# Third mixer's projections as one 512-column and one 256-column matmul per step, with the halves added on VectorE and the norm row multiplied on GpSimd

## The chip, the cores and the metric

The kernel runs on one core of a Trainium2 chip. The metric is device time in microseconds (us); less is better. Below, PE is TensorE (matmuls), DVE is VectorE, ACT is ScalarE, POOL is GpSimd, and SP is the queue that issues the weight loads. PSUM is the memory that PE writes its sums into (eight banks of 512 fp32 columns), SBUF the one that holds everything else.

## The reference

The whole network has four mixers and two feed-forward blocks in a row, for 256 tokens of width 1024. The change is in the third mixer, an mLSTM. Its beginning is this (cut):

```python
x_in, z = jnp.split(h @ w_in, 2, axis=-1)          # h: 256 x 1024, normed; x_in and z: 256 x 2048 each
x_pad = jnp.pad(x_in, ((0, 0), (ML_CONV - 1, 0), (0, 0)))
conv = sum(x_pad[:, tap:tap + S] * conv_w[tap] for tap in range(ML_CONV))      # 4 taps along the tokens
x_conv = jax.nn.silu(conv + conv_b)
q, k, v = headwise(x_conv, w_q), headwise(x_conv, w_k), headwise(x_in, w_v)
gates = jnp.concatenate([q, k, v], axis=-1) @ w_if + b_if
...
return ((hn + skip * x_conv) * jax.nn.silu(z)) @ w_out
```

The factor 1/rms of the norm is one number per token. It commutes with the projection, so the kernel projects first and multiplies by the row of these factors (`Rm`) afterwards.

## The kernel before

**Units.** Weights come from memory in units of 128 x 1024 (one output chunk of 128 channels, or one part of an output matrix). A unit passes four queues: SP loads it into one of 3 `raw` buffers; ACT copies it to a rounded high part `wh` (the split, L1240); DVE makes the low part `wl = raw - wh` (L1784); PE uses both. `wh` and `wl` are rings of 6. ACT and DVE work 4 units ahead of PE: `ahead(u)` on either engine treats unit u + 4.

**A projection.** The activations `hxa` are split likewise, into a high and a low half of 256 columns each that lie side by side. `project` (L545 to L547) adds three products in PSUM for each of 8 steps of the depth: wh x high, wh x low, wl x high, 256 columns each, all into the same 256 columns of a bank. The feed-forward blocks use another form, `both_parts` (L755 to L760): wh times both halves at once, 512 columns, and wl times the high half, 256 columns. The two halves of the bank must then be added by someone.

**The third mixer's first stage** goes over 16 chunks x0 to x15, with four gate chunks z among them. The order of units is x0, x1, x2, z14, z15, x3 to x15, z0, z1 (and later z2 to z13). In iteration c, PE projects x(c) and then does `chunk(c - 3)`: small matmuls of older chunks with the convolved `xconv` and with `xpad` (L860, L868, L875). DVE's iteration c is: the low part of unit x(c + 4), `take` (L1832: PSUM times `Rm` into `xpad`), and the convolution of chunk c (L2212, then three of L2214, all in the one buffer `cacc`). ACT's iteration c is: the split for x(c + 4), silu of chunk c - 1 into `xconv` (L1553), the copy `mq` of what chunk(c - 3) made (L1565), for every fourth chunk two copies `mvt` (L1569), and `skipx` (L1573). DVE subtracts a mean from `mvt` later (`centre`, L2177). Every queue is worked off strictly in the order in which it is written; semaphores join them.

**Buffers.** `xpad` has 4 slots; x(c) goes to PSUM bank 4 + c % 3, so PE may start x(c) only when x(c - 3) has been taken (`proj_taken`). PE does not start chunk(0) before z15 has been taken, since chunk uses its bank.

**After the stage** PE goes on to the scores (L905, L908) as soon as `mq` of chunk 15 is there, then to the sums of the gates (L928), and the rest of the mixer follows.

Of the kernel before, what the change touches and what calls it, by code (L numbers as in the profile page):

```python
# [141 lines left out]

Z_BEFORE = [(4, 5), (6, 8), (9, 10), (11, 14)]
# [47 lines left out]
def build(nc, xT, x_d, memT, mem_d, stream, cols_d, ident_d, causal_d, bias_d, swamask_d, rope_d, sel_d, bd_d, mlw_d,  # L191
          gsel_d, gatew_d, w1_d, w2_d, rows_d, out):
    with ExitStack() as ctx:
# [138 lines left out]
        zhi = place("zhi", F + 8192, [P, 8, T])  # L332
        zpre = place("zpre", F + 16384, [P, 2, T])
# [79 lines left out]
        gsel_landed = sem("gsel_landed")  # L413
# [124 lines left out]
        def _(pe):  # L538
# [341 lines left out]
            for c in range(ML_CH + 3):  # L880
                if c < ML_CH:
                    project(PM["x", c], hxa, 48 if c == 0 else None)
                elif c < ML_CH + 2:
                    project(PM["z", c - ML_CH], hxa)
                if c == 2:
                    project(PM["z", Z_EARLY[0]], hxa)
                    rrow(ROW_ML, 0)
                    project(PM["z", Z_EARLY[1]], hxa)
# [342 lines left out]
        def _(act):  # L1231
# [297 lines left out]

            for c in range(ML_CH + 3):  # L1530
                if c < ML_CH:
                    if c == 0:
                        for t in range(2):
                            act.wait_ge(xg_ready, 2 * t + 2)
                            square(Q_ML, t, src=xg)
                        act.wait_ge(ms_ready, 1)
                        for t in range(2):
                            e = act.activation(std2[:, Q_ML, t:t + 1], ssq[:, Q_ML, t:t + 1], ACT.Sqrt,
                                               bias=eps[:, 1:2], scale=ms[:, t:t + 1])
                        e.then_inc(std2_ready, 1)  # L1540
# [9 lines left out]
                if 1 <= c <= ML_CH:  # L1550

                    act.wait_ge(conv_ready, c)
                    act.activation(xconv[:, c - 1, :], cacc[:], ACT.Silu, bias=col("mlconvb", c - 1))\  # L1553
                        .then_inc(xconv_ready, 1)
# [223 lines left out]
        def _(dve):  # L1778
# [402 lines left out]
            for b in range(4):  # L2181
                dve.memset(xpad[:, b, 0:3], 0.0)
            for c in range(ML_CH + 4):
                if c < ML_CH:
                    xp = xpad[:, c % 4, :]
                    ch = PM["x", c]
                    if c == 0:
                        invert2(Q_FINAL1)
                        dve.scalar_tensor_tensor(out=ms[:], in0=rt2[:, Q_FINAL1, :], scalar=1.0 / D,
                                                 in1=rt2[:, Q_FINAL1, :], op0=ALU.mult, op1=ALU.mult)\  # L2190
                            .then_inc(ms_ready, 1)
                        invert2(Q_ML)
                        link(dve.tensor_tensor(rml[:], rt2[:, Q_FINAL1, :], rt2[:, Q_ML, :], ALU.mult))
                        diagonal(rml)
                        for k in range(3):
                            ahead(PM["x", k].u)
                        rows(ROW_ML, 0, Rm)
                        for k in range(3):
                            take_from(PM["x", k].u, PM["x", k].bank, xpad[:, k, 3:T + 3], Rm)
                        take(PM["z", Z_EARLY[0]], z_of(Z_EARLY[0]), Rm)  # L2200
                    elif c >= 3:
                        ahead(ch.u)

                        if c >= 4:
                            dve.wait_ge(v_done, c - 3)
                        take_from(ch.u, ch.bank, xp[:, 3:T + 3], Rm)
                    dve.wait_ge(proj_taken, ch.n + 1)
                    if c == 6:
                        centre(0)
                    if c >= 1:  # L2210
                        dve.wait_ge(xconv_ready, c)
                    link(dve.tensor_scalar(cacc[:], xp[:, 0:T], col("mlconv", c), None, ALU.mult))  # L2212
                    for tap in (1, 2, 3):
                        e = dve.scalar_tensor_tensor(out=cacc[:], in0=xp[:, tap:tap + T],  # L2214
                                                     scalar=col("mlconv", ML_CH * tap + c), in1=cacc[:],
                                                     op0=ALU.mult, op1=ALU.add)
                        if tap < 3:
                            link(e)
                    e.then_inc(conv_ready, 1)
                    if c == 0:  # L2220
                        take(PM["z", Z_EARLY[1]], z_of(Z_EARLY[1]), Rm)
                    if c < 2:
                        ahead(PM["z", Z_EARLY[c]].u)
# [389 lines left out]
        def _(pool):  # L2613
# [23 lines left out]
            pool.dma_start(gsel[:], gsel_d).then_inc(gsel_landed, 16)  # L2637

# [242 lines left out]
```

## Time and profile before

| | us |
|---|---|
| median of 3 runs | 933.03 (932.85 to 933.27) |
| the profiled execution | 932.55 |
| its span, first to last instruction | 930.8 |
| PE busy | 919.2 (99%) |
| DVE busy | 696.1 (75%) |
| ACT busy | 548.5 (59%) |
| POOL busy | 85.2 (9%) |

The time of the profiled execution exceeds its span by 1.75 us, and lies 0.48 us under the median. Shares of busy time are means over all stages. Matmuls overlap, so a busy PE says that something was in the array, not what limits it; the distance between starts is its pace.

### The profile page before, as it was taken

Reading aid. Unit: us, or ns where it says so; the run is one execution under the profiler, and the core shown is the slowest. Engines: PE = TensorE matmul, PEld = TensorE weight load, DVE = VectorE, ACT = ScalarE, POOL = GpSimd, SP = SyncE. Lnnn points to the kernel's source line nnn. Section 1 sums busy time; section 2 is a strip of 40 time slices with the busy share of each in tenths; the row PEclk is TensorE's granted clock in tenths of the full one; section 3 lists DMA queues with packets and bytes.
Section 4 is the critical chain, followed back from the end, with each engine's and each line's share of the span. In section 5 each row is a group of like instructions: output and inputs, shape, how many; then the busy total and the mean of one; then the engine's idle time right before and its main releaser. Section 6 shows DMA issues by size and latency. Waiting matters only on the chain.

```text
span 930.8 us, 16812 instructions
## 1 busy us (share of the span) xinstructions
PE 919.2 (99%) x6163; PEld 812.9 (87%) x6163; DVE 696.1 (75%) x1250; ACT 548.5 (59%) x965; POOL 85.2 (9%) x105
## 2 busy tenths in 40 slices
PE   8999999999999999999999999999999999999997
PEld 8999888888888987888888888999889789999985
DVE  4978678767666778677766777998687887678875
ACT  5654466545455677655545546765554845477783
POOL 0000011111110000100000000000011005622300
PEclk9999999999999999999999999999999999999999
DMA  8564557665655332666655553443231675423312
GB/s 316 215 205 163 199 177 243 221 215 199 208 201 191 108 119 90 230 226 227 214 190 181 190 190 117 166 154 131 80 107 48 204 286 190 142 88 103 122 42 91
DMA packets 43726, 157.94 MB, mean 170 GB/s; under 512 B 5464, under 2 KB 6248, under 8 KB 42896
## 3 DMA queue, kind: packets, MB, share of 16 engines
q1 hardware_dynamic: 41520, 147.79, 46.3%
q0 software_dynamic: 1856, 8.58, 2.5%
q8 instruction: 41, 0.67, 0.3%
q10 hardware_dynamic: 288, 0.72, 0.2%
q14 instruction: 21, 0.17, 0.1%
HBM read 155.63 MB, written 1.05 MB: 168 GB/s over the span
## 4 chain that ended last, share of the span: by engine, by line
PE 89%; DVE 5%; ACT 4%; DMA 2%; issue 1%; SPq 0%; ACTq 0%; DVEq 0%
PE ps L760 15%; PE ps L545 8%; PE ps L758 8%; PE ps L546 8%; PE ps L547 8%; PE ps L600 7%; PE ps L604 7%; PE ps L602 7%; PE ps L755 2%; PE ps L1154 2%; DMA raw<-stream_dram 2%; PE ps L1103 1%; PE ps L1129 1%; PE ps L756 1%; ACT wh L1240 1%
## 5 line engine op out<-in xcount | busy, mean ns | idle before, releaser
L1784 DVE TENSOR_TENSOR wl<-raw,wh 128x1024 fp32r<-128x1024 f32 x270 | 331.6, 1234 | 97.8 <-ACT wh L1408 48.9
L1240 ACT ACTIVATE wh<-raw 128x1024 fp32r<-128x1024 f32 x174 | 182.3, 1058 | 94.1 <-DMA raw<-stream_dram 83.9
L760 PE MATMUL ps<-hxa,wh 128*128 128x512 f32 x616 | 219.3, 396 | 0.0
L545 PE MATMUL ps<-hxa,wh 128*128 128x256 f32 x672 | 196.6, 293 | 1.8 <-DVE hxa L1795 0.9
L546 PE MATMUL ps<-hxa,wh 128*128 128x256 f32 x672 | 189.9, 283 | 0.0
L547 PE MATMUL ps<-hxa,wl 128*128 128x256 f32 x672 | 189.8, 283 | 0.0
L758 PE MATMUL ps<-hxa,wl 128*128 128x256 f32 x616 | 171.9, 279 | 0.0
L545 PEld LDWEIGHTS ps<-hxa,wh 128*128 128x128 f32 x672 | 128.3, 191 | 11.4 <-issue 7.5
L760 PEld LDWEIGHTS ps<-hxa,wh 128*128 128x128 f32 x616 | 115.6, 188 | 23.8
L1408 ACT ACTIVATE wh<-raw 128x1024 fp32r<-128x1024 f32 x96 | 101.5, 1058 | 57.1 <-PE ps L760 23.8
L546 PEld LDWEIGHTS ps<-hxa,wh 128*128 128x128 f32 x672 | 128.6, 191 | 0.1
L547 PEld LDWEIGHTS ps<-hxa,wl 128*128 128x128 f32 x672 | 128.5, 191 | 0.0
L600 PE MATMUL ps<-wh,y 128*128 128x512 f32 x320 | 126.2, 394 | 0.7 <-DVE y L1865 0.4
L604 PE MATMUL ps<-wl,y 128*128 128x512 f32 x320 | 124.7, 390 | 0.0
L602 PE MATMUL ps<-wh,y 128*128 128x512 f32 x320 | 124.6, 389 | 0.0
L758 PEld LDWEIGHTS ps<-hxa,wl 128*128 128x128 f32 x616 | 116.1, 189 | 3.9
L600 PEld LDWEIGHTS ps<-wh,y 128*128 128x128 f32 x320 | 60.1, 188 | 14.9 <-DVE y L1865 1.9
L604 PEld LDWEIGHTS ps<-wl,y 128*128 128x128 f32 x320 | 60.1, 188 | 12.8
L602 PEld LDWEIGHTS ps<-wh,y 128*128 128x128 f32 x320 | 60.1, 188 | 12.2
L1420 ACT ACTIVATE f_c<-ps 128x512 f32<-128x512 f32 x44 | 26.1, 593 | 49.0 <-PE ps L760 49.0
L755 PE MATMUL ps<-hxa,wh 128*128 128x512 f32 x88 | 34.9, 398 | 0.0
L1673 ACT ACTIVATE nprob<-ps,nmax 128x128 f32<-128x128 f32 (+1 forms) x64 | 26.1, 444 | 6.2 <-DVE nmax L2455 6.2
(370 smaller groups left out, 1346.4 us busy)
## 6 DMA issues: line engine op xcount, KB each, us to landing
raw<-stream_dram SPq DMA_DIRECT2D x271, 512.0 KB, 4.1
biasm<-bias_dram POOLq DMA_DIRECT2D x12, 192.0 KB, 4.3
w<-w_dram POOLq DMA_DIRECT2D x1, 2048.0 KB, 10.6
mlw<-mlw_dram POOLq DMA_DIRECT2D x1, 1056.0 KB, 6.5
x<-x_dram SPq DMA_DIRECT2D x1, 1024.0 KB, 7.8
mem<-memT_dram SPq DMA_DIRECT2D x1, 1024.0 KB, 8.4
memx<-mem_dram SPq DMA_DIRECT2D x1, 1024.0 KB, 6.1
grow<-rows_dram POOLq DMA_DIRECT2D x2, 512.0 KB, 3.8
```

What stands on the lines that cost most here:

```text
L545: pe.matmul(o, wh[:, w_s, w_cols], act[hi], start=start, stop=False, skip_group_check=True)
L546: pe.matmul(o, wh[:, w_s, w_cols], act[lo], start=False, stop=False, skip_group_check=True)
L547: return pe.matmul(o, wl[:, w_s, w_cols], act[hi], start=False, stop=stop, skip_group_check=True)
L600: pe.matmul(o, y[:, yk, 0, tok], wh[:, s % RING, wc], start=first, stop=False, skip_group_check=True)
L602: pe.matmul(o, y[:, yk, 1, tok], wh[:, s % RING, wc], start=False, stop=False, skip_group_check=True)
L604: mm = pe.matmul(o, y[:, yk, 0, tok], wl[:, s % RING, wc], start=False, stop=last, skip_group_check=True)
L755: pe.matmul(o, wh[:, s % RING, wc], hx[:, k, :, :], start=True, stop=False, skip_group_check=True)
L758: pe.matmul(o[:, 0:T], wl[:, s % RING, wc], hx[:, k, 0, :], start=False, stop=False, skip_group_check=True)
L760: return pe.matmul(o, wh[:, s % RING, wc], hx[:, k, :, :], start=False, stop=(k == KC - 1), skip_group_check=True)
L1240: act.activation(wh[:, v % RING, :], raw[:, v % RAW, :], ACT.Copy).then_inc(wh_ready, 1)
L1408: act.activation(wh[:, v % RING, :], raw[:, v % RAW, :], ACT.Copy).then_inc(wh_ready, 1)
L1784: dve.tensor_tensor(wl[:, s % RING, :], raw[:, s % RAW, :], wh[:, s % RING, :].bitcast(F32), ALU.subtract).then_inc(wl_ready, 1)
```

## The change

All 20 projections of this stage (x0 to x15, z14, z15, z0, z1) take the form of the feed-forward blocks, `both_parts`. A unit has 16 matmuls where it had 24. The sum of the two halves is made by two engines: ACT copies the second half from PSUM to `tlo` (`copy_half`, two slots), DVE adds the first half to it (`add_halves`, in the place of `take`). POOL then multiplies the result by `Rm` in place (a loop over 20 entries, new on POOL), and counts it in `x_scaled`. The convolution of chunk c waits for `x_scaled`, and is moved: DVE does the convolution of chunk c - 1 in iteration c (`convolve`), behind the addition of x(c). At the start DVE does z15's addition behind convolution 0, and the two low parts of x5 and x6 ahead of convolution 1. On ACT, silu moves to the end of an iteration from c = 3 on (`silu_conv`), behind `skipx`.

```diff
@@ PE @@
+            def project_both(c, hx, first=None):
+                if c.free:
+                    pe.wait_ge(proj_taken, c.free)
+                weights(c.u)
+                for k in range(KC):
+                    if first is not None:
+                        pe.wait_ge(lo_ready, first + k + 1)
+                    mm = both_parts(c.u, c.bank, hx, k)
+                mm.then_inc(unit_done, 1)
...
-                    project(PM["x", c], hxa, 48 if c == 0 else None)
+                    project_both(PM["x", c], hxa, 48 if c == 0 else None)
...
@@ ACT @@
+            def silu_conv(c):
+                if 1 <= c <= ML_CH:
+                    act.wait_ge(conv_ready, c)
+                    act.activation(xconv[:, c - 1, :], cacc[:], ACT.Silu, bias=col("mlconvb", c - 1))\
+                        .then_inc(xconv_ready, 1)
+            def copy_half(e):
+                i = SCALED[e]
+                if i > 2:
+                    act.wait_ge(proj_taken, PM[SUMMED[i - 3]].n + 1)
+                act.wait_ge(unit_done, PM[e].u + 1)
+                act.activation(tlo[:, i % 2, :], ps[:, PM[e].bank, T:2 * T], ACT.Copy).then_inc(half_copied, 1)
...
                     elif c >= 3:
                         ahead(PM["x", c].u)
+                        copy_half(("x", c))
...
-                if 1 <= c <= ML_CH:
-                    act.wait_ge(conv_ready, c)
-                    act.activation(xconv[:, c - 1, :], cacc[:], ACT.Silu, bias=col("mlconvb", c - 1))\
-                        .then_inc(xconv_ready, 1)
...
                     act.activation(skipx[:, b, :], xconv[:, b, :], ACT.Copy, scale=col("skip", b))\
                         .then_inc(skip_ready, 1)
+                    silu_conv(c)
@@ DVE @@
+            def add_halves(e, dst):
+                i = SCALED[e]
+                dve.wait_ge(half_copied, i)
+                dve.tensor_tensor(dst, ps[:, PM[e].bank, 0:T], tlo[:, i % 2, :], ALU.add).then_inc(proj_taken, 1)
...
+                    convolve(0)
+                    add_halves(("z", Z_EARLY[1]), z_of(Z_EARLY[1]))
+                    for e in Z_EARLY:
+                        ahead(PM["z", e].u)
+                    convolve(1)
+                elif 3 <= c < ML_CH:
+                    ahead(PM["x", c].u)
+                    if c >= 4:
+                        dve.wait_ge(v_done, c - 3)
+                    add_halves(("x", c), xpad[:, c % 4, 3:T + 3])
                 if c >= 7 and (c - 3) % 4 == 3:
                     centre((c - 3) // 4)
+                if 3 <= c < ML_CH + 1:
+                    convolve(c - 1)
+                if c == 6:
+                    centre(0)
@@ POOL @@
+            pool.wait_ge(rrow_ready, ROW_ML + 1)
+            for kind, c in SUMMED:
+                pool.wait_ge(proj_taken, PM[kind, c].n + 1)
+                v = xpad[:, c % 4, 3:T + 3] if kind == "x" else z_of(c)
+                nc.gpsimd.tensor_tensor(v, v, Rm[:], ALU.mult).then_inc(x_scaled, 1)
```

How the queues stand now, at two places. First ACT from the silu of chunk 1 on, before (the `wh` rows are the splits for x7 and x8, one per iteration; the last row is the silu of chunk 3):

```order
L1553 ACTIVATE xconv<-cacc,cols 128x256 [waits conv_ready]
L1240 ACTIVATE wh<-raw 128x1024 [waits landed2,unit_done]
L1553 ACTIVATE xconv<-cacc,cols 128x256 [waits conv_ready]
L1565 ACTIVATE mq<-ps 128x256 [waits qk_ready]
L1573 ACTIVATE skipx<-xconv,cols 128x256
L1240 ACTIVATE wh<-raw 128x1024 [waits landed0,unit_done]
L1553 ACTIVATE xconv<-cacc,cols 128x256 [waits conv_ready]
```

And the same place now, again from the silu of chunk 1 (the `wh` rows are again x7 and x8, `tlo` is the new copy of the second half of x3 and x4):

```order
L1551 ACTIVATE xconv<-cacc,cols 128x256 [waits conv_ready]
L1256 ACTIVATE wh<-raw 128x1024 [waits landed2,unit_done]
L1561 ACTIVATE tlo<-ps 128x256 [waits unit_done,proj_taken]
L1604 ACTIVATE mq<-ps 128x256 [waits qk_ready,x1_ready]
L1612 ACTIVATE skipx<-xconv,cols 128x256
L1551 ACTIVATE xconv<-cacc,cols 128x256 [waits conv_ready]
L1256 ACTIVATE wh<-raw 128x1024 [waits landed0,unit_done]
L1561 ACTIVATE tlo<-ps 128x256 [waits unit_done,proj_taken]
```

The silu of chunk 2 stood behind the split for x7, with `mq` and `skipx` between it and the split for x8; now it stands directly ahead of the split for x8.

Second, DVE from the convolution of chunk 2 on, before (the `wl` rows are the low parts of x7 and x8):

```order
L2212 TENSOR_SCALAR cacc<-xpad,cols 128x256 [waits xconv_ready,proj_taken]
L2214 SCALAR_TENSOR_TENSOR cacc<-xpad,cols,cacc 128x256 [waits dve_chain] x3
L1784 TENSOR_TENSOR wl<-raw,wh 128x1024 [waits wh_ready]
L1832 TENSOR_TENSOR xpad<-ps,Rm 128x256 [waits unit_done]
L2212 TENSOR_SCALAR cacc<-xpad,cols 128x256 [waits xconv_ready,proj_taken]
L2214 SCALAR_TENSOR_TENSOR cacc<-xpad,cols,cacc 128x256 [waits dve_chain] x3
L1784 TENSOR_TENSOR wl<-raw,wh 128x1024 [waits wh_ready]
```

And now (the `wl` rows are again x7 and x8; the convolution between them is that of chunk 2):

```order
L1827 TENSOR_TENSOR wl<-raw,wh 128x1024 [waits wh_ready]
L1892 TENSOR_TENSOR xpad<-ps,tlo 128x256 [waits half_copied]
L2238 TENSOR_SCALAR cacc<-xpad,cols 128x256 [waits xconv_ready,x_scaled]
L2240 SCALAR_TENSOR_TENSOR cacc<-xpad,cols,cacc 128x256 [waits dve_chain] x3
L1827 TENSOR_TENSOR wl<-raw,wh 128x1024 [waits wh_ready]
L1892 TENSOR_TENSOR xpad<-ps,tlo 128x256 [waits half_copied,v_done]
```

Between the low parts of x7 and x8 stood the convolution of chunk 3; now the convolution of chunk 2 stands there.

## Rows read from the trace of the kernel before

**Rows 1.** The page: the chain that ended last, by engine.

```profile
PE 89%; DVE 5%; ACT 4%; DMA 2%; issue 1%; SPq 0%; ACTq 0%; DVEq 0%
```

**Rows 2.** Busy time by stretch (busy us, count; PEclk: granted clock); lines two, three: kernel's start.

```profile
600.00:640.00 40.00, 40.00 (x329) 37.32 (x328) 38.43 (x70) 25.20 (x52) 0.00 (x0) 1.00 0.42 145
6.00:9.00 3.00, 2.34 (x19) 1.97 (x17) 2.28 (x5) 2.94 (x7) 0.00 (x0) 1.00 1.02 407
20.00:25.00 5.00, 4.19 (x34) 3.81 (x33) 3.45 (x8) 4.94 (x9) 0.00 (x0) 1.00 0.72 279
```

**Rows 3.** Who waited for whom, 582 to 660 us: total, times, longest.

```profile
ACT xconv L1553 <- DVE cacc L2214: 18.7, 13, 2.6
```

**Rows 4.** Timeline of PE (start, duration, what): one step of three matmuls in this stage.

```profile
599.90 0.28 PE L545 MATMUL ps<-hxa,wh 128*128 128x256 f32 x1
600.02 0.28 PE L546 MATMUL ps<-hxa,wh 128*128 128x256 f32 x1
600.14 0.28 PE L547 MATMUL ps<-hxa,wl 128*128 128x256 f32 x1
600.26 0.28 PE L545 MATMUL ps<-hxa,wh 128*128 128x256 f32 x1
```

**Rows 5.** Timeline of PE: first matmuls of two neighbouring units of a feed-forward block.

```profile
135.00 0.40 PE L755 MATMUL ps<-hxa,wh 128*128 128x512 f32 x1
...
137.78 0.39 PE L755 MATMUL ps<-hxa,wh 128*128 128x512 f32 x1
```

**Rows 6.** Timeline of DVE in the stage: one iteration and the next one's beginning.

```profile
598.72 1.22 DVE L1784 TENSOR_TENSOR wl<-raw,wh 128x1024 fp32r<-128x1024 f32 x1
599.86 0.42 DVE L1832 TENSOR_TENSOR xpad<-ps,Rm 128x256 f32<-128x256 f32 x1
600.31 0.35 DVE L2212 TENSOR_SCALAR cacc<-xpad,cols 128x256 f32<-128x256 f32 x1
600.70 1.53 DVE L2214 SCALAR_TENSOR_TENSOR cacc<-xpad,cols,cacc 128x256 f32<-128x256 f32 x3
602.14 1.22 DVE L1784 TENSOR_TENSOR wl<-raw,wh 128x1024 fp32r<-128x1024 f32 x1
...
610.58 1.41 DVE L2177 TENSOR_SCALAR mvt<-ps,vmean 128x512 f32<-128x512 f32 x2
611.90 0.35 DVE L2212 TENSOR_SCALAR cacc<-xpad,cols 128x256 f32<-128x256 f32 x1
```

**Rows 7.** Timeline of ACT: around the stage's start, and one iteration.

```profile
590.04 1.06 ACT L1240 ACTIVATE wh<-raw 128x1024 fp32r<-128x1024 f32 x1 [1.18 <-DMA raw<-stream_dram]
592.33 0.51 ACT L1553 ACTIVATE xconv<-cacc,cols 128x256 f32<-128x256 f32 x1 [1.23 <-DVE cacc L2214]
593.24 1.06 ACT L1240 ACTIVATE wh<-raw 128x1024 fp32r<-128x1024 f32 x1 [0.40 <-DMA raw<-stream_dram]
594.21 2.17 ACT L1560 ACTIVATE x<-xg,rt 128x1024 f32<-128x1024 f32 x2
...
598.84 0.51 ACT L1553 ACTIVATE xconv<-cacc,cols 128x256 f32<-128x256 f32 x1 [1.10 <-DVE cacc L2214]
599.25 0.36 ACT L1565 ACTIVATE mq<-ps 128x256 f32<-128x256 f32 x1
599.52 0.50 ACT L1573 ACTIVATE skipx<-xconv,cols 128x256 f32<-128x256 f32 x1
599.92 1.05 ACT L1240 ACTIVATE wh<-raw 128x1024 fp32r<-128x1024 f32 x1
602.26 0.51 ACT L1553 ACTIVATE xconv<-cacc,cols 128x256 f32<-128x256 f32 x1 [1.30 <-DVE cacc L2214]
```

**Rows 8.** Timeline of DVE at the stage's start: takes of x0 to x2 and z14, convolution 0.

```profile
589.06 1.09 DVE L1832 TENSOR_TENSOR xpad<-ps,Rm 128x256 f32<-128x256 f32 x3
590.06 0.42 DVE L1832 TENSOR_TENSOR zhi<-ps,Rm 128x256 f32<-128x256 f32 x1
590.39 0.34 DVE L2212 TENSOR_SCALAR cacc<-xpad,cols 128x256 f32<-128x256 f32 x1
```

**Rows 9.** Timeline of PE: chunk(0), unit starts of x5 and x9, chunk(15), first scores.

```profile
594.15 0.60 PE L860 MATMUL ps<-xconv,mbd 128*128 128x256 f32 x2
...
599.44 0.39 PE L545 MATMUL ps<-hxa,wh 128*128 128x256 f32 x1
...
615.98 0.39 PE L545 MATMUL ps<-hxa,wh 128*128 128x256 f32 x1
...
652.92 0.60 PE L860 MATMUL ps<-xconv,mbd 128*128 128x256 f32 x2
...
654.46 1.99 PE L905 MATMUL ps<-mq,xconv 128*128 128x256 f32 x8
```

**Rows 10.** Timeline of DVE and POOL in the fourth mixer, where both are busy.

```profile
843.97 0.42 DVE L1834 SCALAR_TENSOR_TENSOR nq<-ps,R 128x256 f32<-128x256 f32 x1 [0.49 <-PE ps L547]
...
844.53 0.79 POOL L2691 TENSOR_TENSOR nqr<-nq,rope 128x256 f32<-128x256 f32 x1 [5.54 <-DVE nq L1834]
...
848.89 0.73 POOL L2693 TENSOR_TENSOR partner<-partner,rope 128x256 f32<-128x256 f32 x1 [3.56 <-DMA partner<-nq]
849.01 1.68 DVE L1784 TENSOR_TENSOR wl<-raw,wh 128x1024 fp32r<-128x1024 f32 x1
849.76 1.52 POOL L2696 TENSOR_TENSOR nqr<-nqr,partner 128x256 f32<-128x256 f32 x1
850.62 0.95 DVE L1865 TENSOR_TENSOR y<-n_y,y 128x256 fp32r<-128x256 f32 x1
```

**Rows 11.** The same lines over the whole program: duration in ns, min/median/max.

```profile
L1784 DVE TENSOR_TENSOR wl<-raw,wh x270: 1207/1224/2042, 12.4 to 914.6; 128x1024 fp32r<-128x1024 f32 x135
L1865 DVE TENSOR_TENSOR y<-n_y,y x8: 414/422/949, 850.6 to 909.8; 128x256 fp32r<-128x256 f32 x8
```

**Rows 12.** Groups on POOL over the whole program: busy us, mean ns, idle before.

```profile
L2691 POOL TENSOR_TENSOR nqr<-nq,rope 128x256 f32<-128x256 f32 x7 | 7.3, 1039 | 35.6 <-DVE nq L1834 35.6
```

More of the change, by code:

```diff
@@ L140 @@
 UNITS = _units
+SUMMED = [("x", c) for c in range(3)] + [("z", c) for c in Z_EARLY] + [("x", c) for c in range(3, ML_CH)]
+SUMMED += [("z", 0), ("z", 1)]
+SCALED = {e: i + 1 for i, e in enumerate(SUMMED)}
 Z_BEFORE = [(4, 5), (6, 8), (9, 10), (11, 14)]
@@ L332, in build @@
         zhi = place("zhi", F + 8192, [P, 8, T])
+        tlo = place("tlo", xsq_at, [P, 2, T])
         zpre = place("zpre", F + 16384, [P, 2, T])
@@ L1544, in _ @@
                         ahead(PM["z", Z_EARLY[0]].u)
+                        for e in SUMMED[0:4]:
+                            copy_half(e)
                     elif c >= 3:
                         ahead(PM["x", c].u)
+                        copy_half(("x", c))
                 elif c < ML_CH + 2:
                     ahead(PM["z", c - ML_CH].u)
[L1550 to L1554 removed]
+                if c > ML_CH:
+                    copy_half(("z", c - ML_CH - 1))
+                if c < 3:
+                    silu_conv(c)
                 if c == 1:
                     ahead(PM["z", Z_EARLY[1]].u)
+                    copy_half(("z", Z_EARLY[1]))
                     act.wait_ge(rt2_ready, Q_FINAL1 + 1)
@@ L2182, in _ @@
                 dve.memset(xpad[:, b, 0:3], 0.0)
-            for c in range(ML_CH + 4):
[L2184 to L2223, printed above, removed]
@@ new lines, in convolve @@
+            def convolve(c):
+                xp = xpad[:, c % 4, :]
+                dve.wait_ge(x_scaled, SCALED["x", c])
+                if c >= 1:
+                    dve.wait_ge(xconv_ready, c)
+                link(dve.tensor_scalar(cacc[:], xp[:, 0:T], col("mlconv", c), None, ALU.mult))
+                for tap in (1, 2, 3):
+                    e = dve.scalar_tensor_tensor(out=cacc[:], in0=xp[:, tap:tap + T],
+                                                 scalar=col("mlconv", ML_CH * tap + c), in1=cacc[:],
+                                                 op0=ALU.mult, op1=ALU.add)
+                    if tap < 3:
+                        link(e)
+                e.then_inc(conv_ready, 1)
@@ new lines, in _ @@
+            for c in range(ML_CH + 4):
+                if c == 0:
+                    invert2(Q_FINAL1)
+                    dve.scalar_tensor_tensor(out=ms[:], in0=rt2[:, Q_FINAL1, :], scalar=1.0 / D,
+                                             in1=rt2[:, Q_FINAL1, :], op0=ALU.mult, op1=ALU.mult)\
+                        .then_inc(ms_ready, 1)
+                    invert2(Q_ML)
+                    link(dve.tensor_tensor(rml[:], rt2[:, Q_FINAL1, :], rt2[:, Q_ML, :], ALU.mult))
+                    diagonal(rml)
+                    for k in range(3):
+                        ahead(PM["x", k].u)
+                    rows(ROW_ML, 0, Rm)
+                    for k in range(3):
+                        add_halves(("x", k), xpad[:, k, 3:T + 3])
+                    add_halves(("z", Z_EARLY[0]), z_of(Z_EARLY[0]))
+                    convolve(0)
[8 more added lines that the diff above has]
+                    add_halves(("x", c), xpad[:, c % 4, 3:T + 3])
@@ L2229, in _ @@
                 if ML_CH < c <= ML_CH + 2:
-                    take(PM["z", c - ML_CH - 1], z_of(c - ML_CH - 1), Rm)
+                    add_halves(("z", c - ML_CH - 1), z_of(c - ML_CH - 1))
             dve.wait_ge(gsum_ready, 1)
```

18 lines of the change are left out of this document (12 added, 6 removed).

## The prediction

> **What bounds the kernel now.** The first thing to read is the chain that ended last: 89% of it is PE [rows 1]. In the stage of the change, 600 to 640 us, PE is busy throughout at a granted clock of 1.00, the 2.4 GHz level, but DVE is busy for 38.43 of 40 us too [rows 2]. So the next question is how far DVE is behind PE's pace. From x5 to x9 PE takes 615.98 - 599.44 = 16.54 us for four units with their small matmuls, 4.14 us each [rows 9]. DVE's iteration takes from one `wl` to the next, 602.14 - 598.72 = 3.42 us [rows 6], and every fourth has 1.32 us more for the mean (611.90 - 610.58 [rows 6]). That is 3.75 us on average: DVE has 0.39 us to spare per chunk, and only because it waits for nobody. ACT is the engine that waits: 18.7 us, 13 times, for the convolution [rows 3]. Its queue is the one to follow, since the change moves silu in it.
>
> **Matmuls.** A step of three matmuls takes 600.26 - 599.90 = 0.36 us [rows 4], a unit of eight 2.88 us. A unit in the other form, in a feed-forward block, takes 137.78 - 135.00 = 2.78 us [rows 5]. The columns are the same, 768 per step; what goes is one start in three. That saves 0.10 us a unit. Of 20 units x0 hardly gains, since it waits for the halves of `hxa` one by one; 19 x 0.10 = 1.9 us. This is the whole gain the change can have, while PE sets the pace.
>
> **A round through two engines, per chunk.** Before, the split of x(c + 4) stood on ACT behind the silu of chunk c - 2. DVE needed that split one whole convolution later, so the silu's wait cost nothing. Now silu c - 2 is still what stands ahead of that split, but DVE does convolution c - 2 immediately ahead of its low part of x(c + 4). So DVE finishes a convolution, ACT does its silu, ACT does the next split, and only then can DVE go on. Behind the waiting low part are queued the addition and the next convolution, and for that convolution the next silu waits: a closed round. Its length:
> - convolution: first op to last end, 600.70 + 1.53 - 600.31 = 1.92 us [rows 6];
> - handing over to ACT: last end 602.23 [rows 6], silu starts 602.26 [rows 7], 0.03;
> - silu until ACT starts the next op, 599.25 - 598.84 = 0.41 [rows 7];
> - split, 1.05 to its end [rows 7], and 0.03 to DVE;
> - low part until DVE starts the next op, 599.86 - 598.72 = 1.14 [rows 6];
> - addition in the place of `take`, PSUM and SBUF in like it. The next convolution no longer depends on it but on the one before it, so it counts with the pace of three takes in a row, about 0.34 (1.09 us for three, each 0.42 long [rows 8]).
> Sum 4.92 us, against PE's 4.14 - 0.10 = 4.04. The copy of the second half costs the path nothing here: ACT does it (0.36 us at the length of `mq` [rows 7]) while DVE does the low part; were that cover gone, it would add its 0.36. `mq` and `skipx` are covered by the convolution.
>
> **The start.** ACT's split for x5 starts at 590.04, since its load sets it [rows 7]; the first `take`s did not wait for it, but the four new copies stand behind it. ACT is free at 590.04 + 0.97 (594.21 - 593.24 [rows 7]) = 591.01. With two slots, copies and additions alternate: copy 0.36, add 0.42, copy 0.36, each with 0.03 between, then two additions at 0.34: convolution 0 begins at 592.92, before at 590.39 [rows 8], and ends at 594.84. Then silu, the split for x6, the copy of z15: 0.03 + 0.41 + 0.97 + 0.36 + 0.03, so z15 is added at 596.64 (done 597.06). PE waits for that before chunk(0), which it began at 594.15 [rows 9]. DVE goes on with two low parts and convolution 1, 596.64 + 0.34 + 2 x 1.14 + 1.92 = 601.18. ACT's two ops of 2.17 us on `x` fit under it. After silu and split (1.52 with both handovers) DVE begins the low part of x7 at 602.70; before at 598.72 [rows 6].
>
> **To the end of the stage.** Iterations 3 to 15 are 13 rounds; the twelve up to the last begin 12 x 4.92 = 59.04 us, and two means stand in the round (1.32 each; the one at c = 6 is done while DVE waits). The last round counts up to its convolution's end, 1.14 + 0.34 + 1.92 = 3.40. So convolution 14 ends at 602.70 + 59.04 + 2.64 + 3.40 = 667.78. Convolution 15 then waits for silu 14, as there is one `cacc`: 0.03 + 0.51 + 0.03 + 1.92, end at 670.27. ACT then has silu 15 (0.41), a split (0.97), a copy (0.27, the pace of `mq`), `mq`, `skipx` (0.40), a copy and `mq` 15 (0.36), with handovers 3.01 us: 673.28. PE's scores wait for `mq` 15; before, they began at 654.46 [rows 9]. That is **18.8 us later**. PE's 1.9 us are inside its new waits and are worth nothing. What follows is a chain as before, so I pass the delay on whole.
>
> **POOL's 20 multiplications.** Their results are needed a round later, so their own length is covered. What is not: both operands of the multiplication lie in SBUF, as do both of the last three ops of the convolution and both of the low part. Rows of the fourth mixer show what such neighbours do: a low part takes 1.68 us beside a POOL op, where the median is 1.22, and another such op 0.95 in place of 0.42 [rows 10, 11]; POOL's op beside them takes 1.52, the one before 0.73 [rows 10]. So one overlap costs DVE 0.46 to 0.53. The multiplication starts just after the addition, at the same time as the convolution: one overlap in 11 rounds (in the two with a mean it is over before), three in convolution 0 (x1, x2, z14) and one at z15. With 0.50 each, 15 x 0.50 = 7.5 us. Bounds: nothing, if the starts miss each other; 0.87 each, if POOL takes its mean of 1.04 us [rows 12] and DVE's op waits for the end of it. (DVE's op would start 0.34 + 0.39 = 0.73 us after the addition does [rows 6, 8]; POOL's starts 0.42 + 0.14 after it [rows 10], and ends at 1.29 if it takes 0.73 [rows 10], at 1.60 if it takes 1.04.)
>
> The Trainium skill, page "SBUF — State Buffer", section "Who interferes with whom", speaks against this part of the change: a DVE instruction with two SBUF inputs contends with a GpSimd instruction that reads SBUF, and whichever starts first holds the shared port for its whole instruction. The trace agrees (1.68 against 1.22 us [rows 10, 11]). By that rule alone an overlap would cost 1.29 - 0.73 = 0.56, and the sum would be 27.2 instead of 26.3.
>
> **Sum.** 18.8 + 7.5 = 26.3 us. The profiled execution took 932.55 and would take 958.9; the median lies 0.48 above it, so I forecast 959.3.
>
> **Rivals.**
> - PE keeps the pace: 933.03 - 1.9 = 931.1, faster. This needs the round to be at most 4.04 us, that is 0.88 us less than the rows give, or a low part that doesn't wait for the split behind the silu. For it: PE sets the end everywhere now. Against it: the order of both queues. 0.04.
> - The rounds fit, and only the start costs: chunk(0) waits until about 597.1 to 598.6, at most 4.4 us, less 1.9: about 935.5. 0.05.
> - POOL and DVE miss each other: 951.8. 0.20.
> - POOL's op is as long as its mean, 0.87 an overlap: 18.8 + 13.1, 964.9. 0.12.
> - PE, now with gaps of a microsecond and more, is granted the 1.2 GHz level. Then its 4.04 us double to 8.1, it is the bound again, and 13 x (8.1 - 5.4) = 35 us come on top: 994. Against it: at the kernel's start it was busy 2.34 of 3 and 4.19 of 5 us and kept 1.00 [rows 2]; here it would be busy about 75%. 0.04.
> The forecast has 0.55.
>
> **How the numbers follow.** The range from 949 to 966 takes in the forecast and both cases of POOL, 0.87 in all, with 2 to 3 us below the lowest for handovers and the end of the stage. Timing tells a difference of about 0.2%, 1.9 us, from none. Faster by more than that: 0.04; within it: 0.02, from the case in which only the start costs; slower: 0.94.
>
> **What would show it.** In the profile after: DVE waiting some 1.5 us before each `wl` of this stage, released by ACT's split; rounds of 4.9 to 5.4 us between the starts of two `wl`; a long first op of the last three of each convolution, beside POOL; PE idle before the small matmuls, released by ACT's silu; the scores at about 680 us of the span. Wrong would be the theory if PE were still without gaps in this stage, or if DVE's `wl` waited for nothing; then the round was not closed. If the round stands at 4.9, only POOL's price was wrong.

## The result, and the profile after

The kernel with the change takes **959.85 us** (median, 957.88 to 961.90), the kernel before 933.15 beside it: a ratio of 1.028, 95% interval 1.0262 to 1.0298, estimated from all their runs (the two medians alone give 1.0286). The forecast was 959.3. The profiled execution of after took 961.9 us, its span is 960.2, so its rows describe an execution 2.05 us above the median, the slowest of the four.

Where the 29.4 us between the two spans lie is read from two rows of PE: the first matmul on `hxa` for x0, and the first scores. Timeline of PE, kernel before (the scores are in [rows 9]) and then after:

```profile
575.81 0.36 PE L545 MATMUL ps<-hxa,wh 128*128 128x256 f32 x1
```

```profile
576.15 0.47 PE L771 MATMUL ps<-hxa,wh 128*128 128x512 f32 x1
...
679.53 1.99 PE L921 MATMUL ps<-mq,xconv 128*128 128x256 f32 x8 [0.72 <-ACT mq L1604]
```

The stage took 654.46 - 575.81 = 78.65 us and takes 679.53 - 576.15 = 103.38: **24.73 us** more. Ahead of it 0.34 were lost, and behind it 960.2 - 679.53 = 280.67 instead of 276.34, 4.33 more, to which I come back. "Stage" below is this distance in the one profiled execution of each kernel; it leaves out what happens ahead of and behind it.

The page of after, chain that ended last, by engine [rows 1]:

```profile
PE 75%; DVE 10%; ACT 6%; issue 3%; POOL 3%; DMA 2%; SPq 0%; ACTq 0%; DVEq 0%; POOLq 0%
```

PE falls from 89% to 75%, DVE and ACT rise: in part of the span another engine sets the end. (Not all of the fall is this stage's: e6 below, whose stage is only 1 us longer than before, still has 83%, with 3% for POOL in the fourth mixer.) The stretches [rows 2] say where:

```profile
600.00:640.00 40.00, 33.53 (x205) 26.19 (x204) 29.85 (x49) 19.12 (x41) 6.35 (x8) 1.00 0.32 109
640.00:680.00 40.00, 32.62 (x183) 25.24 (x182) 28.62 (x49) 22.27 (x52) 4.69 (x7) 0.91 0.29 99
```

PE was busy throughout, now 33.5 of 40 us; DVE had 38.43, now 29.85. No engine is full any more, and each waits for another. Who waits for whom, 582 to 690 us of after (total, times, longest; before, of the waits between these engines ACT's was the only large one [rows 3]):

```profile
ACT xconv L1551 <- DVE cacc L2240: 41.7, 16, 3.1
DVE wl L1827 <- ACT wh L1256: 18.9, 14, 1.5
...
PE ps L876 <- ACT xconv L1551: 12.9, 10, 2.8
```

ACT waits for DVE and DVE for ACT, each once a chunk, and PE for both. One round, timeline of DVE after [rows 6]:

```profile
611.01 1.23 DVE L1827 TENSOR_TENSOR wl<-raw,wh 128x1024 fp32r<-128x1024 f32 x1 [1.52 <-ACT wh L1256]
612.16 0.42 DVE L1892 TENSOR_TENSOR xpad<-ps,tlo 128x256 f32<-128x256 f32 x1
612.49 0.34 DVE L2238 TENSOR_SCALAR cacc<-xpad,cols 128x256 f32<-128x256 f32 x1
612.87 1.78 DVE L2240 SCALAR_TENSOR_TENSOR cacc<-xpad,cols,cacc 128x256 f32<-128x256 f32 x3
616.17 1.23 DVE L1827 TENSOR_TENSOR wl<-raw,wh 128x1024 fp32r<-128x1024 f32 x1 [1.52 <-ACT wh L1256]
```

From `wl` to `wl` 5.16 us, before 3.42 [rows 6]. In the 1.52 us of the wait ACT does, timeline of ACT after [rows 7]:

```profile
614.69 0.51 ACT L1551 ACTIVATE xconv<-cacc,cols 128x256 f32<-128x256 f32 x1 [2.77 <-DVE cacc L2240]
615.10 1.04 ACT L1256 ACTIVATE wh<-raw 128x1024 fp32r<-128x1024 f32 x1
```

The convolution ends at 614.65, silu starts at 614.69, the split for the next low part at 615.10 and ends at 616.14; DVE goes on at 616.17.

### The profile page after: what moved, and what is told of

It is laid out like the page before. It is cut to its first block, busy times and chain, and to the rows that moved or that the text cites. A ratio compares the mean times of both kernels' runs of the same rounds, so it can differ in the third digit from the quotient of the medians.

```text
span 960.2 us, 16552 instructions
## 1 busy us (share of the span) xinstructions
PE 929.2 (97%) x6003; PEld 810.2 (84%) x6003; DVE 702.0 (73%) x1250; ACT 554.0 (58%) x985; POOL 103.2 (11%) x125
## 3 DMA queue, kind: packets, MB, share of 16 engines
HBM read 155.63 MB, written 1.05 MB: 163 GB/s over the span
## 4 chain that ended last, share of the span: by engine, by line
PE 75%; DVE 10%; ACT 6%; issue 3%; POOL 3%; DMA 2%; SPq 0%; ACTq 0%; DVEq 0%; POOLq 0%
PE ps L776 15%; PE ps L774 7%; PE ps L616 7%; PE ps L618 7%; PE ps L620 7%; PE ps L549 5%; PE ps L550 5%; PE ps L551 5%; DVE cacc L2240 3%; POOL blocks L2726 3%; ACT wh L1256 3%; DMA raw<-stream_dram 2%; PE ps L771 2%; DVE wl L1827 2%; PE ps L1170 2%
## 5 line engine op out<-in xcount | busy, mean ns | idle before, releaser
L776 PE MATMUL ps<-hxa,wh 128*128 128x512 f32 x756 | 271.3, 398 | 0.0
L774 PE MATMUL ps<-hxa,wl 128*128 128x256 f32 x756 | 212.4, 281 | 0.1
L776 PEld LDWEIGHTS ps<-hxa,wh 128*128 128x128 f32 x756 | 142.9, 189 | 29.3
L549 PE MATMUL ps<-hxa,wh 128*128 128x256 f32 x512 | 149.2, 291 | 1.1 <-DVE wl L1827 0.8
L774 PEld LDWEIGHTS ps<-hxa,wl 128*128 128x128 f32 x756 | 143.7, 190 | 5.9 <-DVE hxa L1848 0.4
L550 PE MATMUL ps<-hxa,wh 128*128 128x256 f32 x512 | 144.7, 283 | 0.0
L551 PE MATMUL ps<-hxa,wl 128*128 128x256 f32 x512 | 144.6, 282 | 0.0
L549 PEld LDWEIGHTS ps<-hxa,wh 128*128 128x128 f32 x512 | 97.8, 191 | 7.2 <-issue 5.1
L550 PEld LDWEIGHTS ps<-hxa,wh 128*128 128x128 f32 x512 | 98.0, 191 | 0.0
L551 PEld LDWEIGHTS ps<-hxa,wl 128*128 128x128 f32 x512 | 97.9, 191 | 0.0
L771 PE MATMUL ps<-hxa,wh 128*128 128x512 f32 x108 | 45.2, 419 | 2.3 <-DVE xpad L1892 2.3
L1551 ACT ACTIVATE xconv<-cacc,cols 128x256 f32<-128x256 f32 x16 | 8.1, 508 | 41.7 <-DVE cacc L2240 41.7
```

The costliest lines, as they stand in the source:

```text
L549: pe.matmul(o, wh[:, w_s, w_cols], act[hi], start=start, stop=False, skip_group_check=True)
L550: pe.matmul(o, wh[:, w_s, w_cols], act[lo], start=False, stop=False, skip_group_check=True)
L551: return pe.matmul(o, wl[:, w_s, w_cols], act[hi], start=False, stop=stop, skip_group_check=True)
L771: pe.matmul(o, wh[:, s % RING, wc], hx[:, k, :, :], start=True, stop=False, skip_group_check=True)
L774: pe.matmul(o[:, 0:T], wl[:, s % RING, wc], hx[:, k, 0, :], start=False, stop=False, skip_group_check=True)
L776: return pe.matmul(o, wh[:, s % RING, wc], hx[:, k, :, :], start=False, stop=(k == KC - 1), skip_group_check=True)
```

## Experiments

| kernel | stage, us | median, us | ratio to before (95%) |
|---|---|---|---|
| before | 78.65 | 933.1 to 933.9 | |
| after | 103.38 | 959.85 | 1.0280 (1.0262 to 1.0298) |
| e1: split ahead of silu again | 84.58 | 940.25 | 1.0077 (1.0059 to 1.0095) |
| e2: POOL does one column | 98.38 | 955.23 | 1.0229 (1.0209 to 1.0249) |
| e3: copies ahead at the start | 98.35 | 954.13 | 1.0225 (1.0203 to 1.0246) |
| e4: before, with the round alone | 93.38 | 949.03 | 1.0160 (1.0141 to 1.0179) |
| e5: three matmuls per step | 102.42 | 957.36 | 1.0256 (1.0234 to 1.0279) |
| e6: e1 and e3 | 79.72 | 935.48 | 1.0026 (1.0014 to 1.0038) |
| e7: e6 with three matmuls | 80.66 | 936.22 | 1.0031 (1.0020 to 1.0042) |
| e8: e6, POOL one column | 78.50 | 934.82 | 1.0020 (1.0009 to 1.0032) |
| e9: e6, another order at the start | 78.96 | 934.69 | 1.0008 (0.9998 to 1.0019) |

The theory: the closed round costs the most, the start and POOL's neighbourhood the rest, and the matmuls save nothing. The rivals: matmul form, clock or POOL is the main cause.

### e1: is the round closed by the order of silu and split?

```diff
@@ ACT, iteration c @@
-                        ahead(PM["x", c].u)
...
-                    ahead(PM["z", c - ML_CH].u)
...
+                if c == 2:
+                    ahead(PM["x", 3].u)
...
+                    if c < ML_CH + 1:
+                        ahead((PM["x", c + 1] if c + 1 < ML_CH else PM["z", c + 1 - ML_CH]).u)
                     silu_conv(c)
```

> The changed kernel with one thing moved: on ScalarE the split for x(c+5) stands ahead of the silu at the end of an iteration, not behind it (c = 2 to 16). Closed-round theory: VectorE's low part no longer waits for that silu, its iteration is some 3.6 us and TensorE sets the pace again, so only the late start (chunk(0) some 5 us late) is left: 936 to 940 us, and no wait of 1.5 us ahead of the low parts in the trace. If POOL's multiplications or the copies themselves make the delay, it stays above 950 us.

Measured: 940.25 us, stage 84.58, **18.80 us less** than after. One move on ACT gives back three quarters of the loss; matmuls, additions and POOL's work are those of after. The time lies just above the expected 936 to 940. Timeline of DVE in e1:

```profile
608.09 1.22 DVE L1827 TENSOR_TENSOR wl<-raw,wh 128x1024 fp32r<-128x1024 f32 x1
...
611.63 1.22 DVE L1827 TENSOR_TENSOR wl<-raw,wh 128x1024 fp32r<-128x1024 f32 x1
```

`wl` no longer waits, and the distance is 3.54 us. PE then waits at three places only, all at the start; timeline of PE in e1:

```profile
594.13 0.47 PE L771 MATMUL ps<-hxa,wh 128*128 128x512 f32 x1 [2.14 <-DVE xpad L1892]
...
599.94 0.70 PE L876 MATMUL ps<-xconv,mbd 128*128 128x256 f32 x2 [1.50 <-DVE zhi L1892]
...
605.12 0.70 PE L876 MATMUL ps<-xconv,mbd 128*128 128x256 f32 x2 [1.66 <-ACT xconv L1551]
```

### e2: what do POOL's multiplications cost?

```diff
@@ POOL @@
-                nc.gpsimd.tensor_tensor(v, v, Rm[:], ALU.mult).then_inc(x_scaled, 1)
+                nc.gpsimd.tensor_tensor(v[:, 0:1], v[:, 0:1], Rm[:, 0:1], ALU.mult).then_inc(x_scaled, 1)
```

> The changed kernel with POOL multiplying one column in place of 256, so the norm factor is left out for all tokens but the first. By the prediction's 0.50 us an overlap: 7.5 us less, 952 us. By the trace of the changed kernel, where the last three ops of a convolution take 0.25 to 0.35 us more beside POOL: 4 to 5 us less, 955 us, with rounds of 4.9 us. If POOL is what closes the round: 935 us.

Measured: 955.23 us, stage 98.38, 5.00 less than after (how much of that one overlap costs is worked out further below). Timeline of DVE in e2:

```profile
609.77 1.22 DVE L1827 TENSOR_TENSOR wl<-raw,wh 128x1024 fp32r<-128x1024 f32 x1 [1.52 <-ACT wh L1256]
...
611.63 1.53 DVE L2240 SCALAR_TENSOR_TENSOR cacc<-xpad,cols,cacc 128x256 f32<-128x256 f32 x3
614.67 1.23 DVE L1827 TENSOR_TENSOR wl<-raw,wh 128x1024 fp32r<-128x1024 f32 x1 [1.52 <-ACT wh L1256]
```

The last three ops are back at 1.53 us as before, and the round is 4.90. The wait of 1.52 stays: POOL is not what closes the round.

### e3: what does the start cost?

```diff
@@ ACT, start @@
-                        ahead(PM["z", Z_EARLY[0]].u)
                         for e in SUMMED[0:4]:
                             copy_half(e)
+                        ahead(PM["z", Z_EARLY[0]].u)
+                        copy_half(("z", Z_EARLY[1]))
...
-                    copy_half(("z", Z_EARLY[1]))
```

> The changed kernel with the four first copies of second halves ahead of the split for x5, and z15's copy directly behind that split. The rounds are left as they are. By the steps of the prediction for the start, the first convolution begins some 4 us sooner and the low part of x7 5 to 6.5 us sooner: 953 to 956 us. If the delay at the start is caught up in the rounds anyway: no change, 960 us.

Measured: 954.13 us, stage 98.35, 5.03 less. Timeline of DVE in e3: convolution 0, z15's addition, and the first low part that waits:

```profile
591.84 0.40 DVE L2238 TENSOR_SCALAR cacc<-xpad,cols 128x256 f32<-128x256 f32 x1
...
594.44 0.41 DVE L1892 TENSOR_TENSOR zhi<-ps,tlo 128x256 f32<-128x256 f32 x1
...
601.02 1.23 DVE L1827 TENSOR_TENSOR wl<-raw,wh 128x1024 fp32r<-128x1024 f32 x1 [1.52 <-ACT wh L1256]
```

The start moves earlier as a whole, by somewhat less than expected: convolution 0 by 594.70 - 591.84 = 2.86 us instead of 4 (594.70 and 605.75 are rows of after, shown further below), the low part of x7 by 605.75 - 601.02 = 4.73 instead of 5 to 6.5. The wait of 1.52 us per round stays.

### e4: the round alone, in the kernel before

The other way round: three matmuls, `take` by `Rm`, nothing on POOL, but silu at the end of ACT's iteration and DVE's order as in the change.

```diff
@@ ACT, iteration c @@
+                if 1 <= c < 3:
+                    silu_conv()
...
+                    if c <= ML_CH:
+                        silu_conv()
@@ DVE, iteration c @@
-                    link(dve.tensor_scalar(cacc[:], xp[:, 0:T], col("mlconv", c), None, ALU.mult))
...
+                if 3 <= c < ML_CH + 1:
+                    convolve(c - 1)
```

> The kernel before with nothing but the order of the change: silu at the end of ScalarE's iteration from c = 3 on, VectorE convolves chunk c - 1 in iteration c, start as in the change; the matmuls stay three per step, no copies, no additions, nothing on POOL. Closed-round theory: rounds of 4.9 us, low part of x7 at 598.9, scores at about 669 us of the span in place of 654.5, so 947 us (945 to 949). If the new matmul form, the copies or POOL make the delay: 933 us, unchanged.

Measured: 949.03 us, at the upper edge of what was expected, stage 93.38, 14.73 more than before. The order alone makes the round, without any other part of the change. Timeline of DVE in e4, and its wait (total, times, longest):

```profile
602.79 1.23 DVE L1790 TENSOR_TENSOR wl<-raw,wh 128x1024 fp32r<-128x1024 f32 x1 [1.52 <-ACT wh L1240]
...
607.69 1.23 DVE L1790 TENSOR_TENSOR wl<-raw,wh 128x1024 fp32r<-128x1024 f32 x1 [1.52 <-ACT wh L1240]
```

```profile
DVE wl L1790 <- ACT wh L1240: 18.9, 14, 1.5
```

4.90 us, where the prediction summed 4.92 from rows of the kernel before; and the wait is the one of after to the tenth.

### e5 and e7: what is the matmul form worth?

The halves still lie side by side in the bank, but each step has three matmuls of 256 columns: in after (e5), and in the kernel with an open round (e7).

```diff
@@ PE, project_both @@
-                    mm = both_parts(c.u, c.bank, hx, k)
+                    w, wc = c.u % RING, slice(k * P, k * P + P)
+                    pe.matmul(ps[:, c.bank, 0:T], wh[:, w, wc], hx[:, k, 0, :], ...)
+                    pe.matmul(ps[:, c.bank, T:2 * T], wh[:, w, wc], hx[:, k, 1, :], ...)
+                    mm = pe.matmul(ps[:, c.bank, 0:T], wl[:, w, wc], hx[:, k, 0, :], ...)
```

> The changed kernel with three matmuls of 256 columns per step again (low half's product into the second half of the bank), all else as in the change, so that TensorE needs 0.10 us more per unit. Closed-round theory: TensorE waits in this stage anyway, so nothing changes, 959 to 960.5 us. If TensorE's pace still mattered: 1.9 us more, 962 us.

> e6 with three matmuls of 256 columns per step. If TensorE sets the pace in e6, this is 1.5 to 1.9 us slower than e6. If VectorE does (its round of 3.55 us plus a mean of 1.32 us every fourth, against 4.04 us), no difference.

Measured: in the closed round the three matmuls cost nothing: 957.36 us and a stage of 102.42, 0.96 less than after. I read no gain from that, since single runs of the two kernels overlap (956.39 to 959.62, and 957.88 to 961.90). With the round open (e7 against e6) they cost 0.94 us of stage, 80.66 against 79.72, but here too single runs overlap (934.84 to 938.07, and 933.73 to 938.49), and medians 0.74 apart decide nothing. The pace of PE does. From chunk(2) to the scores PE has no wait of 0.1 us or more in either kernel; timeline of PE in e6, then in e7:

```profile
603.93 0.59 PE L876 MATMUL ps<-xconv,mbd 128*128 128x256 f32 x2
...
655.10 1.99 PE L921 MATMUL ps<-mq,xconv 128*128 128x256 f32 x8
```

```profile
604.45 0.60 PE L882 MATMUL ps<-xconv,mbd 128*128 128x256 f32 x2
...
656.48 1.99 PE L927 MATMUL ps<-mq,xconv 128*128 128x256 f32 x8
```

That is 655.10 - 603.93 = 51.17 us with the joined matmul and 656.48 - 604.45 = 52.03 with three, for the 12 units x6 to x15, z0 and z1. The gain is 0.86 us there, 0.07 us a unit where PE sets the pace, and zero where it doesn't. The prediction had 0.10 a unit, from a feed-forward block, and e7's expectation 1.5 to 1.9 us.

### e6 and e8: both moves together, and POOL once more

e6 is e1 and e3 in one kernel. e8 is e6 with e2's line on POOL.

```diff
@@ ACT, start @@
-                        ahead(PM["z", Z_EARLY[0]].u)
                         for e in SUMMED[0:4]:
                             copy_half(e)
+                        ahead(PM["z", Z_EARLY[0]].u)
+                        copy_half(("z", Z_EARLY[1]))
@@ ACT, iteration c @@
-                        ahead(PM["x", c].u)
...
+                if c == 2:
+                    ahead(PM["x", 3].u)
...
-                    copy_half(("z", Z_EARLY[1]))
...
+                    if c < ML_CH + 1:
+                        ahead((PM["x", c + 1] if c + 1 < ML_CH else PM["z", c + 1 - ML_CH]).u)
                     silu_conv(c)
```

> The changed kernel with both repairs: the split for x(c+5) ahead of the silu, and the first four copies ahead of the split for x5 with z15's copy behind it. Of e1's 940.3 us, TensorE's three waits near the start (2.14, 1.50 and 1.66 us in its trace) should go: 933 to 936 us. If the whole of the matmuls' gain then shows: 931 to 932 us. If the start's repair does not add to the other: 940 us.

> e6 with POOL multiplying one column in place of 256 (the norm factor is left out for all tokens but the first). With an open round VectorE has some 0.2 us to spare per chunk, so the 0.25 to 0.35 us of waiting beside POOL cost little: 0 to 2 us less than e6. If the port costs as in the closed round: 4.6 us less.

Measured: e6 935.48 us, stage 79.72, which is 23.66 less than after; the two moves alone gave 18.80 and 5.03, in sum 23.83. The causes add up and nothing large is left. Of e1's three waits of PE the one before x3 is gone; the other two are shorter, but they stay. Timeline of PE in e6, its only waits of 0.1 us and more between x0 and the scores:

```profile
594.06 0.67 PE L876 MATMUL ps<-xconv,mbd 128*128 128x256 f32 x2 [0.61 <-ACT xconv L1551]
...
598.95 0.70 PE L876 MATMUL ps<-xconv,mbd 128*128 128x256 f32 x2 [1.45 <-ACT xconv L1551]
```

e8 takes 1.22 us off e6's stage; the medians, 0.66 apart, overlap in their runs. Where the 1.22 lie the traces tell: from chunk(2) to the scores e8 takes 654.76 - 603.63 = 51.13 us and e6 51.17, the same. So inside the open rounds the overlaps with POOL cost nothing: PE sets the pace, and DVE has the time. What they cost is at the start, where PE waits 1.00 us in e8, once, instead of 0.61 + 1.45 = 2.06.

### e9: is there a version that beats both?

DVE does convolution 1 ahead of the low part of x6, and z14's addition behind convolution 0.

```diff
@@ DVE, start, e6 to e9 @@
-                    add_halves(("z", Z_EARLY[0]), z_of(Z_EARLY[0]))
                     convolve(0)
-                    add_halves(("z", Z_EARLY[1]), z_of(Z_EARLY[1]))
                     for e in Z_EARLY:
-                        ahead(PM["z", e].u)
+                        add_halves(("z", e), z_of(e))
+                    ahead(PM["z", Z_EARLY[0]].u)
                     convolve(1)
+                    ahead(PM["z", Z_EARLY[1]].u)
```

> The kernel of the open round with the start moved (the split ahead of the silu again, the first four copies ahead of the split for x5), and now DVE does convolution 1 ahead of the low part of x6 and the addition of z14 behind convolution 0. In the run without these two moves PE still waited twice, 0.61 us before chunk(0) and 1.45 us before chunk(1), and that was all that the trace named; the stage took 79.72 us and the whole 935.48. Theory: the gain of 1.9 us in the matmuls is hidden behind these two waits only. Then both go, the stage takes 77.7 to 78.3 us, and the time is 933.5 to 934.5. Rival one: VectorE, busy throughout there, sets the end: the wait comes back a chunk later, the stage stays at 79 to 80 us, the time at 935 to 936. Rival two: convolution 1 ahead of the low part of x6 makes PE wait for x6's weights: stage 80 to 81 us, 936 to 937.

Measured: 934.69 us, ratio 1.0008 (0.9998 to 1.0019), stage 78.96: between theory and first rival. The same two waits of PE in e9, and chunk(2) behind them:

```profile
596.35 0.70 PE L876 MATMUL ps<-xconv,mbd 128*128 128x256 f32 x2 [0.20 <-DVE zhi L1892]
600.76 0.70 PE L876 MATMUL ps<-xconv,mbd 128*128 128x256 f32 x2 [0.89 <-ACT xconv L1551]
...
605.78 0.59 PE L876 MATMUL ps<-xconv,mbd 128*128 128x256 f32 x2
```

and chunk(2) in the kernel before:

```profile
602.42 0.60 PE L860 MATMUL ps<-xconv,mbd 128*128 128x256 f32 x2
```

The waits shrink from 2.06 to 1.09 us. From chunk(2) to the scores e9 takes 656.95 - 605.78 = 51.17 us, like e6, and the kernel before 654.46 - 602.42 = 52.04: 0.87 us are won. From x0 to chunk(2) e9 takes 605.78 - 577.99 = 27.79 us and the kernel before 602.42 - 575.81 = 26.61: the start, with its two waits, loses 1.18. No version measured here is faster than the kernel before.

## Why the prediction came out right, step by step

**The bound moved as said.** "DVE waiting some 1.5 us before each `wl` of this stage, released by ACT's split" is the row with 14 waits of 1.52 us. e1 (without) and e4 (with nothing else) show it as the cause: shown, from both sides.

**The length of the round** was summed as 4.92 us and measures 4.90 (e2, e4); with POOL beside it 5.16 to 5.26 against the forecast's 5.42.

**POOL: the mechanism holds, the term was mis-sized.** 15 x 0.50 = 7.5 us were forecast; e2 measures 5.00, and 0.38 of them are not POOL's, since they lie ahead of the first addition, where POOL has nothing to do yet. Timeline of DVE, after and then e2:

```profile
593.15 1.30 DVE L1892 TENSOR_TENSOR xpad<-ps,tlo 128x256 f32<-128x256 f32 x3 [3.79 <-ACT tlo L1561]
```

```profile
593.59 1.30 DVE L1892 TENSOR_TENSOR xpad<-ps,tlo 128x256 f32<-128x256 f32 x3 [3.43 <-ACT tlo L1561]
```

Counted from x0 that is 593.15 - 576.15 = 17.00 and 593.59 - 576.97 = 16.62 us. From there to the low part of x7 after takes 12.60 us and e2 11.28: four overlaps at 0.33. From there to the scores it is 73.78 and 70.48: eleven overlaps at 0.30. In all 4.62 us, 0.31 an overlap. Two rows of after show an overlap, timeline of POOL and of DVE (a second pair stands above: DVE at 612.87):

```profile
607.39 0.78 POOL L2694 TENSOR_TENSOR xpad<-xpad,Rm 128x256 f32<-128x256 f32 x1 [6.07 <-DVE xpad L1892]
612.65 0.68 POOL L2694 TENSOR_TENSOR xpad<-xpad,Rm 128x256 f32<-128x256 f32 x1 [4.49 <-DVE xpad L1892]
```

```profile
607.61 1.88 DVE L2240 SCALAR_TENSOR_TENSOR cacc<-xpad,cols,cacc 128x256 f32<-128x256 f32 x3
```

DVE's three ops take 1.88 and 1.78 us instead of 1.53 (e2): 0.35 and 0.25 more. POOL's op has 608.17 - 607.61 = 0.56 and 613.33 - 612.87 = 0.46 us to go when DVE's starts. So the loss follows the rest of POOL's op, but is 0.21 shorter both times. The rows of the kernel before say much the same: in [rows 10] POOL's two ops had 849.62 - 849.01 = 0.61 and 851.28 - 850.62 = 0.66 us to go, and DVE lost 0.46 and 0.53, which is 0.15 and 0.13 less. The step of the prediction that was off took these losses as a fixed price of an overlap. The price depends on how much of POOL's op is left, and here less was left. The Trainium skill, page "SBUF — State Buffer", section "Who interferes with whom", calls the shared port an exclusive lock and lets the order of issue decide who blocks. If DVE's op waited for all the rest of POOL's, it would lose 0.56 and 0.46; the trace agrees that the loss hangs on the end of the first one, and differs in the amount. What the 0.21 us are, no run here tells.

**The start was too optimistic.** Convolution 0 was to begin at 592.92, z15 to be added by 597.06 and x7's low part to begin at 602.70, or 604.70 with the four overlaps there. Timelines of ACT, DVE and PE after [rows 7 to 9]:

```profile
591.36 1.06 ACT L1256 ACTIVATE wh<-raw 128x1024 fp32r<-128x1024 f32 x1 [2.10 <-DMA raw<-stream_dram]
```

```profile
594.70 0.41 DVE L2238 TENSOR_SCALAR cacc<-xpad,cols 128x256 f32<-128x256 f32 x1
...
599.16 0.42 DVE L1892 TENSOR_TENSOR zhi<-ps,tlo 128x256 f32<-128x256 f32 x1 [1.79 <-ACT tlo L1561]
...
605.75 1.23 DVE L1827 TENSOR_TENSOR wl<-raw,wh 128x1024 fp32r<-128x1024 f32 x1 [1.52 <-ACT wh L1256]
```

```profile
599.63 0.70 PE L876 MATMUL ps<-xconv,mbd 128*128 128x256 f32 x2 [1.24 <-DVE zhi L1892]
```

The order of events is the predicted one: copies behind the split for x5, PE held at chunk(0) by z15. But x5's weights landed later, so the split starts at 591.36 instead of 590.04; 0.34 us of that is the shift of the whole stage, the rest I did not follow. x7's low part is 1.05 us later than the sum with overlaps.

**The sum.** The scores were forecast at 680.75 and stand at 679.53: the start 1.05 later, the part behind it 2.3 shorter, of which 11 x 0.20 = 2.2 are POOL's mis-sized overlaps. Without POOL's price, in e2, the stage is 98.38 - 78.65 = 19.73 us above before's, where the prediction had 18.8. Of the 29.4 us between the two spans 24.73 lie in the stage and 4.33 behind it; how much of this the median has is not known, since the profiled execution was 2.05 us above it. That the forecast is within 0.6 us of the median is therefore partly luck: POOL cost 2.9 us less than forecast (4.6 against 7.5), the start and the program behind the stage cost more.

**The rivals.** "Only the start costs" had 935.5; e1 is that case and takes 940.25. Its price was too low because PE waits not only for z15 (1.50) but also before x3 (2.14) and before chunk(1) (1.66), and because the gain on PE is 0.07 us a unit instead of 0.10. "POOL and DVE miss each other" had 951.8; e2 takes 955.23, with 0.2 us left in POOL's op. That PE keeps the pace was excluded by the waits. A lower clock of PE is not the cause either: from 600 to 640 us it was granted 1.00, and the rounds there already take their 5.16 to 5.26 us.

**What stays open.** From the scores to the end of the span the kernel before took 276.34 us and e7 276.52; most of the others took 277.2 to 277.9, e4 279.95 and after 280.67. The changed kernels lie 0.4 to 2 us further above the kernel before than their stages say. The change's own ops behind the scores, POOL's multiplications of z0 and z1 (0.73 us each) and the addition of z1, don't explain it: e7 has them and stands within 0.2 us of the kernel before, e4 has none and stands 3.6 above. Most of the difference lies in the fourth mixer, between POOL's memsets of `partner` and `vx`: 32.2 us in before and e7, 34.7 in e4 and after, 33.5 to 33.6 in the others. There POOL does two groups of 16 multiplications into `blocks`, together 24.1 us in before and e7, 26.6 in e4 and after, 25.4 to 25.5 in the others. The second group, timeline of POOL before, then after:

```profile
792.83 11.20 POOL L2669 TENSOR_TENSOR blocks<-vraw,cols 64x120 f32<-64x120 f32 x16
```

```profile
819.03 13.26 POOL L2726 TENSOR_TENSOR blocks<-vraw,cols 64x120 f32<-64x120 f32 x16
```

So it is these ops that take longer. Why they do, and what made up the other 1.9 us of after's 4.33, these runs do not settle.

## What to carry to other kernels

When a step is moved in an in-order queue, follow the loop: if engine A's next item waits for B, and B's item stands behind one that waits for A's last, the two engines no longer overlap, and the pace is the sum of their parts in the loop, whatever the matmuls save. Such a round can be summed from durations of the trace before the change, here to 0.02 us. It showed in this profile as several engines, none of them full, with a wait of the same length in nearly every iteration. And a saving read in another place is an estimate: 0.10 us a unit in the feed-forward block was 0.07 here, and an overlap with POOL that cost 0.50 in the fourth mixer cost 0.31 here, as less of POOL's op was left.

## What the runs showed of the hardware

Behind some waits of PE its granted clock fell; that this would make PE the bound again the prediction had given 0.04. Stretches of after, and the timeline of PE at x3:

```profile
594.00:596.00 2.00, 2.00 (x8) 1.71 (x8) 1.91 (x4) 0.32 (x1) 2.00 (x4) 0.50 0.03 8
596.00:598.00 2.00, 2.00 (x9) 1.72 (x9) 1.32 (x2) 0.60 (x2) 0.56 (x1) 0.65 0.00 0
```

```profile
593.83 0.61 PE L771 MATMUL ps<-hxa,wh 128*128 128x512 f32 x1 [2.35 <-DVE xpad L1892]
...
595.30 0.63 PE L776 MATMUL ps<-hxa,wh 128*128 128x512 f32 x1
595.94 0.63 PE L776 MATMUL ps<-hxa,wh 128*128 128x512 f32 x1
...
597.66 0.40 PE L776 MATMUL ps<-hxa,wh 128*128 128x512 f32 x1
...
598.01 0.39 PE L776 MATMUL ps<-hxa,wh 128*128 128x512 f32 x1
```

After 2.35 us without a matmul PE worked at 0.50, the 1.2 GHz level: 595.94 - 595.30 = 0.64 us a step; from 597.66 on a matmul takes 0.40 again and a step 598.01 - 597.66 = 0.35. The fall need not show at once: in e1 PE waited 2.14 us before x3, its first matmul then took 0.47 as at full speed, and the clock granted was 0.87 from 594 to 596 us and 0.50 only from 596 to 598. In after it cost nothing, since PE waited another 1.24 us for z15 right behind it. From 640 to 680 us the mean is 0.91, and there too PE had time to spare (32.6 us busy of 40): the rounds without a mean still take 5.16 to 5.26 us. What a slower clock costs where PE sets the pace, no run here shows.
